# A hybrid decoder step on eight cores: the order of the feed-forward's weight groups and the place of the samples' small products

## The diff under test

- Slots 11 to 15 are reordered on every engine: two of the four state updates of a sample quarter move to the next slot, between and behind q and k; VectorE's scaling, evictions, rotation and gating, ScalarE's first-layer evictions, GpSimd's additions and masks, and SyncE's loads change places. The samples' small convolution moves from VectorE in slot 6 to GpSimd in slot 4.
- The feed-forward's two-block weight group holds blocks 0 and 1 and is worked first; the group that is loaded in single blocks follows as blocks 2 to 5.
- The samples' output product and norm run one to four blocks earlier, and their up products run in nine pieces behind blocks 13 to 21. Both sample banks are handed over at block 21.

```diff
     return d
 
-UP_GROUPS = [(0, 512), (512, 512), (1024, 512), (1536, 512), (2048, 512), (2560, 256)]
+UP_GROUPS = [(256, 512), (768, 512), (1280, 512), (1792, 512), (2304, 512), (0, 256)]
 
 def allocate(nc, es):
...
 def sp_slot(e, G, B, S, F, tau):
     if tau >= 11 and tau < 15:
         sp_store_S(e, G, B, S, F, tau - 11)
-    if tau + 5 < NT + 4:
-        sp_load_x(e, G, B, S, tau + 5)
     if tau == 10:
         e.wait_ge(S["s_prod"], 1)
         sp_load_S(e, G, B, S, 0)
     if 11 <= tau <= 13:
         e.wait_ge(S["d_So"], 16 * (tau - 10))
         sp_load_S(e, G, B, S, tau - 10)
+    if tau + 5 < NT + 4:
+        sp_load_x(e, G, B, S, tau + 5)
     if 1 <= tau < NT - 1:
         e.wait_ge(S["rot"], tau + 1 if tau >= 2 else 1)
         e.dma_start(out=B["tab"][:], in_=G["c_rope"][cols(tau + 1)]).then_inc(S["d_tab"], 16)
...
 
 def pe_slot(e, B, S, F, tau):
     T = tau
-    if tau >= 1:
-        pe_L2(e, B, S, F, tau - 1)
-    if T != 1:
-        pe_qk(e, B, S, F, T)
+    if tau >= 11:
+        pe_qk_half(e, B, S, F, T, 0)
+        if tau < 15:
+            pe_skv(e, B, S, F, tau - 11, 2)
+            pe_skv(e, B, S, F, tau - 11, 3)
+        if tau >= 14:
+            pe_L2(e, B, S, F, tau - 1)
+        pe_qk_half(e, B, S, F, T, 1)
+        if tau < 14:
+            pe_L2(e, B, S, F, tau - 1)
+    else:
+        if tau >= 1:
+            pe_L2(e, B, S, F, tau - 1)
+        if T != 1:
+            pe_qk(e, B, S, F, T)
     if tau >= 1:
         pe_o_kv(e, B, S, F, tau - 1)
     if T == 0:
...
         pe_bg(e, B, S, F, tau)
     pe_scores(e, B, S, F, T)
     if 10 <= tau <= 13:
-        pe_s_group(e, B, S, F, tau - 10)
+        pe_s_out(e, B, S, F, tau - 10)
+        for h in range(2):
+            pe_skv(e, B, S, F, tau - 10, h)
 
 def pe_qk(e, B, S, F, T):
-    e.wait_ge(S["free5"], F.up("5", "x", T))
-    pe_fill(e, S, F, "01", "qk", T)
     for j in range(2):
-        e.wait_ge(S["d_win%d" % j], 16)
-        if T >= 2:
-            e.wait_ge(S["free%d" % j], F.up(str(j), "vg", T - 1))
-        i = pe_in(e, B, S, F, T, j, B["ps%d" % j])
-    i.then_inc(S["full01"], 1)
+        pe_qk_half(e, B, S, F, T, j)
+
+
+def pe_qk_half(e, B, S, F, T, j):
+    if j == 0:
+        e.wait_ge(S["free5"], F.up("5", "x", T))
+        pe_fill(e, S, F, "01", "qk", T)
+    e.wait_ge(S["d_win%d" % j], 16)
+    if T >= 2:
+        e.wait_ge(S["free%d" % j], F.up(str(j), "vg", T - 1))
+    i = pe_in(e, B, S, F, T, j, B["ps%d" % j])
+    if j == 1:
+        i.then_inc(S["full01"], 1)
 
 def pe_scores(e, B, S, F, T):
...
         i.then_inc(S["full5"], 1)
 
-SKV_BANK = ["4", "5", "6", "4"]
-
-
-def pe_s_group(e, B, S, F, g):
+SKV_BANK = ["4", "6", "5", "4"]
+
+
+def pe_s_out(e, B, S, F, g):
     e.wait_ge(S["d_S"], 16 * (g + 1))
     e.wait_ge(S["s_qm"], g + 1)
     pe_fill(e, S, F, "5", "so", g)
...
         for j in range(4):
             i = e.matmul(B["ps5"][0:NS, cols(h)], B["s_QM"][:, h, j, :], B["s_S"][:, j, h, :], start=j == 0, stop=j == 3)
     i.then_inc(S["full5"], 1)
+
+
+def pe_skv(e, B, S, F, g, h):
+    bank = SKV_BANK[h]
     e.wait_ge(S["s_krbf"], 1)
     e.wait_ge(S["s_vg"], g + 1)
-    for h in range(4):
-        bank = SKV_BANK[h]
-        pe_fill(e, S, F, bank, "skv", g, h)
-        e.matmul(B["ps" + bank][:, :], B["s_krbf"][:, cols(h)], B["s_vg"][:, h, :, :], start=True, stop=True
-                 ).then_inc(S["full" + bank], 1)
+    pe_fill(e, S, F, bank, "skv", g, h)
+    e.matmul(B["ps" + bank][:, :], B["s_krbf"][:, cols(h)], B["s_vg"][:, h, :, :], start=True, stop=True
+             ).then_inc(S["full" + bank], 1)
+
+
+def up_place(m):
+
+    return (5, m) if m < 2 else divmod(m - 2, 4)
 
 def up_group(B, m):
-    g, c = divmod(m, 4)
+    g, c = up_place(m)
     return B["wc%d" % g], B["wg%d" % g], c
 
 def wait_up(e, S, m):
 
-    k, c = divmod(m, 4)
+    k, c = up_place(m)
     if k == 0:
         e.wait_ge(S["d_u0%d" % c], 32)
     else:
...
             if s == 0:
                 pe_tail(e, B, S, F, m)
             pe_ffn_bg(e, B, S, F, s, m)
-        if s == 0:
-            pe_s_up(e, B, S, F)
         if s + 1 < NST:
             pe_x(e, B, S, F, NT + 4 * s + 4)
         if s == 0:
...
         for h in range(4):
             i = e.transpose(B["ps7"][:, h * NS:(h + 1) * NS], B["s_proj"][0:NS, cols(4 + h)], B["ident"][0:NS, 0:NS])
         i.then_inc(S["full7"], 1)
-    if (s, m) == (0, 8):
+    if (s, m) == (0, 7):
         e.wait_ge(S["free7"], F.up("7", "srT"))
         e.wait_ge(S["s_hl"], 1)
         pe_fill(e, S, F, "7", "swo")
...
                 i = e.matmul(B["ps7"][:, n * NS:(n + 1) * NS], B["wout"][:, kc, cols(n)], B["s_catT"][:, kc, :], start=kc == 0,
                              stop=kc == 7)
         i.then_inc(S["full7"], 1)
-    if (s, m) == (0, 11):
+    if s == 0 and m in S_UP_WITH:
+        pe_s_up(e, B, S, F, S_UP_WITH[m])
+    if (s, m) == (0, 9):
         e.wait_ge(S["s_sq2"], 1)
         pe_sum(e, B, S, F, "7", "ss2", B["s_sq"])
     if (s, m) == (1, 2):
...
         pe_sum(e, B, S, F, "7", "ss3", B["s_sq"])
 
-def pe_s_up(e, B, S, F):
-
-    e.wait_ge(S["s_h2"], 1)
+S_UP_WITH = {13: (0, 3), 14: (3, 6), 15: (6, 9), 16: (9, 12), 17: (12, 14), 18: (14, 16), 19: (16, 18), 20: (18, 20), 21: (20, 22)}
+
+
+def pe_s_up(e, B, S, F, blocks):
+
+    if blocks[0] == 0:
+        e.wait_ge(S["s_h2"], 1)
+        for bank in ("0", "1"):
+            pe_fill(e, S, F, bank, "su")
     for bank in ("0", "1"):
-        pe_fill(e, S, F, bank, "su")
-        for n in range(NFF):
-            w = up_group(B, n)[int(bank)]
+        for n in range(*blocks):
+            place = up_group(B, n)
             for kc in range(8):
-                i = e.matmul(B["ps" + bank][:, n * NS:(n + 1) * NS], w[:, n % 4, kc, :], B["s_hT"][:, kc, :],
+                i = e.matmul(B["ps" + bank][:, n * NS:(n + 1) * NS], place[int(bank)][:, place[2], kc, :], B["s_hT"][:, kc, :],
                              start=kc == 0, stop=kc == 7)
-        i.then_inc(S["full" + bank], 1)
+        if blocks[1] == NFF:
+            i.then_inc(S["full" + bank], 1)
 
 def pe_s_down(e, B, S, F):
...
     T = tau
     if tau >= 1:
         act_gates(e, B, S, F, tau - 1)
+    if 11 <= tau <= 13:
+        act_L1(e, B, S, F, T)
+    if tau >= 1:
         act_decay(e, B, S, F, tau - 1, c)
-    if T != 1:
+    if T != 1 and not 11 <= tau <= 13:
         act_L1(e, B, S, F, T)
     e.wait_ge(S["full6"], F.up("6", "qkT", T))
     e.activation(B["qkT%d" % (T % 2)][:].rearrange("p a b -> p (a b)"), B["ps6"][:, :].bitcast(BF16), AF.Copy
...
 
 def act_ffn_bg(e, B, S, F, s, m):
-    if (s, m) == (0, 10):
+    if (s, m) == (0, 9):
         e.wait_ge(S["s_x1"], 1)
         e.wait_ge(S["d_gf"], 16)
         e.activation(B["s_sq"][:], B["s_x1"][:], AF.Square).then_inc(S["s_sq2"], 1)
...
 
 def dve_slot(e, B, S, F, tau, c):
     T = tau
-    if tau >= 6:
-        dve_x1(e, B, S, F, tau - 6, 1)
-    if tau >= 2:
+    if 11 <= tau <= 14:
+        if tau < 14:
+            dve_scale(e, B, S, F, tau + 4)
+        for h in (2, 3):
+            dve_s_state(e, B, S, F, tau - 11, h)
+        if tau == 14:
+            dve_scale(e, B, S, F, tau + 4)
+        for half in range(2):
+            dve_x1(e, B, S, F, tau - 6, half)
+        dve_rope(e, B, S, F, T)
         dve_ret(e, B, S, F, tau - 2)
-    if T != 1:
-        dve_scale(e, B, S, F, tau + 4)
-        dve_rope(e, B, S, F, T)
+    else:
+        if tau >= 6:
+            dve_x1(e, B, S, F, tau - 6, 1)
+        if tau >= 2:
+            dve_ret(e, B, S, F, tau - 2)
+        if T != 1:
+            dve_scale(e, B, S, F, tau + 4)
+            dve_rope(e, B, S, F, T)
     if tau >= 1:
         dve_bn(e, B, S, F, tau - 1, c)
         dve_kv(e, B, S, F, tau - 1, c)
...
     if tau not in BG_EARLY:
         dve_bg(e, B, S, F, tau, c)
     if 10 <= tau <= 13:
-        dve_s_group(e, B, S, F, tau - 10)
-    if tau >= 5:
+        dve_s_out(e, B, S, F, tau - 10)
+        for h in (0, 1):
+            dve_s_state(e, B, S, F, tau - 10, h)
+    elif 5 <= tau < 10 or tau >= 14:
         dve_x1(e, B, S, F, tau - 5, 0)
 
...
     if tau == 6:
         e.wait_ge(S["free5"], F.up("5", "ada", 9))
         e.scalar_tensor_tensor(B["gsf"][:], B["modT"][:, 4, :, 16], 1.0, V(B, "g_ffn"), ALU.add, ALU.mult).then_inc(S["gsf"], 1)
-    if tau == 6:
-        dve_s_conv(e, B, S, c)
     if tau == 9:
         o = VFM["b_r"][0]
         e.wait_ge(S["full5"], F.up("5", "sg"))
...
         e.tensor_tensor(B["s_catT"][:, 4:8, :], B["s_a"][:], B["s_gl"][:], ALU.mult).then_inc(S["s_hl"], 1)
 
-def dve_s_group(e, B, S, F, g):
-
-    st, osum = B["s_S"], B["s_proj"][:, 0:512]
+def dve_s_out(e, B, S, F, g):
+
+    osum = B["s_proj"][:, 0:512]
     e.wait_ge(S["full5"], F.up("5", "so", g))
     e.wait_ge(S["s_osum"], g + 1)
     e.tensor_tensor(osum, B["ps5"][0:NS, :], osum, ALU.add).then_inc(S["free5"], 1)
     if g < 3:
         e.wait_ge(S["free5"], F.up("5", "so", g))
         e.nop().then_inc(S["s_osum"], 1)
-    for h in range(4):
```

(60 more changed lines are left out.)

## The computation

```python
h = rmsnorm(x, g_mix) * (1.0 + scale_m) + shift_m
proj = h @ w_in                                   # q, k, v, g_ret, x_lru, g_lru
o, s_ret_new = retention(rotary(q), rotary(k) * d ** -0.5, v, s_ret)
ret_out = silu(g_ret) * groupnorm(o)
xc, s_conv_lru_new = causal_dwconv(x_lru, s_conv_lru, conv_lru_w, conv_lru_b)
hl, s_h_new = rg_lru(xc, s_h, pos, w_r, b_r, w_i, b_i, lam)
x = x + gate_m * (concatenate([ret_out, hl * gelu(g_lru)]) @ w_out)
h = rmsnorm(x, g_ffn) * (1.0 + scale_f) + shift_f
u, gv = h @ w_up_conv, h @ w_up_gate              # 1024 -> 2816 each
uc, s_conv_ffn_new = causal_dwconv(u, s_conv_ffn, conv_ffn_w, conv_ffn_b)
x = x + gate_f * ((gelu(uc) * gv) @ w_down)
y = rmsnorm(x, g_final)
```

## The kernel as it stood

| | before |
|---|---|
| time, median of 3 runs | 929.45 us |
| the profiled execution: its time | 929.51 us |
| its slowest core (core 2): span | 928.0 us |
| the other cores: spans | 913.7 to 921.5 us |
| TensorE busy | 828.6 us (89%) |
| VectorE, ScalarE, GpSimd busy | 560.2, 423.2, 281.3 us |
| mean granted TensorE clock, core 2 | 0.967 |
| granted clock from 500 to 520 us | 0.71 |
| DMA share from 420 to 470, 470 to 510, 530 to 535 us | 1.09, 1.05, 0.00 |
| TensorE waits for up weights (L900) | 2.3 us, once |
| TensorE waits for issue in the samples' up products (L983) | 6.1 us, twice |
| TensorE (L853, L681, L683) waits for VectorE's L1547 and L1554 | 2.7, and 1.1 + 1.0 + 0.7 us |

### Profiler output for the unedited kernel

How to read it: one execution, slowest core, us unless ns; L and a number is a source line. 1 busy time by engine, 2 the same in 40 slices (tenths; PEclk the granted TensorE clock), 3 DMA queues, 4 the chain that set the end, 5 groups by cost and what they waited for, 6 DMA issues and landing times.

```text
span 928.0 us, 16108 instructions; the slowest of 8 cores (913.7 to 928.0 us)
## 1 busy us (share of the span) xinstructions
PE 828.6 (89%) x5188; PEld 413.4 (45%) x5188; DVE 560.2 (60%) x1004; ACT 423.2 (46%) x712; POOL 281.3 (30%) x394
## 2 busy tenths in 40 slices
PE   0557899889989999988998899999999999999996
PEld 0533454445444444443444554444444444444442
DVE  0065778888987787994466124766337662376634
ACT  3024878767875655771333113443225432243410
POOL 4222456545575644551121131120410103200000
PEclk9999999989999999999999699999999999999998
DMA  8999975565645756999999635000350002520011
GB/s 213 171 172 188 189 148 114 110 132 128 183 125 136 201 153 181 192 179 169 208 247 179 124 71 136 23 25 1 80 141 32 24 1 69 123 105 1 1 36 80
DMA packets 52450, 111.05 MB, mean 120 GB/s; under 512 B 10336, under 2 KB 20240, under 8 KB 51088
## 3 DMA queue, kind: packets, MB, share of 16 engines
q0 software_dynamic: 19824, 53.22, 35.8%
q1 hardware_dynamic: 32544, 56.80, 19.1%
HBM read 126.70 MB, written 21.84 MB: 160 GB/s over the span
## 4 chain that ended last, share of the span: by engine, by line
PE 67%; DMA 10%; DVE 9%; issue 6%; POOL 4%; ACT 2%; another core or an unknown queue 1%; DVEq 0%; SPq 0%; POOLq 0%; ACTq 0%
PE ps L900 16%; PE ps L904 16%; PE ps L932 15%; PE ps L655 7%; DMA sb_wada<-w_ada 3%; PE ps L782 3%; DMA sb_wg<-w_upg 3%; PE ps L672 2%; DMA sb_s_S<-st_ret 2%; PE ps L846 2%; POOL sb_h L1827 2%; PE ps L983 1%; DVE sb_m L1352 1%; PE ps L647 1%; DMA sb_xe<-xp 1%
## 5 line engine op out<-in xcount | busy, mean ns | idle before, releaser
L900 PE MATMUL ps<-sb_hT,sb_wc 128*128 128x512 bf16 x704 | 167.9, 382 | 3.4 <-DMA sb_wg<-w_upg 2.3
L904 PE MATMUL ps<-sb_hT,sb_wg 128*128 128x512 bf16 x704 | 166.3, 379 | 0.7 <-DVE sb_aT L1652 0.7
L1642 DVE SCALAR_TENSOR_TENSOR sb_ac<-ps,sb_vfm,sb_ac 128x511 f32<-128x511 f32 (+1 forms) x176 | 131.9, 749 | 49.5 <-ACT sb_ac L1187 33.0
L655 PE MATMUL ps<-sb_win,sb_hT 128*128 128x512 bf16 x512 | 127.9, 406 | 11.4 <-DMA sb_win<-w_in 5.0
L900 PEld LDWEIGHTS ps<-sb_hT,sb_wc 128*128 128x128 bf16 x704 | 68.9, 99 | 86.5 <-issue 6.0
L904 PEld LDWEIGHTS ps<-sb_hT,sb_wg 128*128 128x128 bf16 x704 | 68.0, 98 | 85.8 <-issue 6.0
L932 PE MATMUL ps<-sb_wdn_hi,sb_aT 128*128 128x512 bf16 x448 | 103.1, 382 | 0.0
L1186 ACT ACTIVATE sb_ucar<-ps 128x2 f32<-128x2 f32 x88 | 15.3, 173 | 192.0 <-PE ps L900 191.8
L1827 POOL TENSOR_TENSOR sb_h<-sb_xt,sb_sh_row 128x1024 bf16<-128x1024 f32 x28 | 69.0, 2464 | 60.7 <-DVE sb_xt L1318 44.3
L1678 DVE TENSOR_TENSOR sb_yt<-ps,sb_gate_f 128x512 f32<-128x512 f32 x32 | 21.8, 690 | 107.1 <-PE ps L932 62.5
L655 PEld LDWEIGHTS ps<-sb_win,sb_hT 128*128 128x128 bf16 x512 | 50.8, 103 | 78.9 <-issue 32.9
(11 more groups left out here) (253 smaller groups left out, 1231.8 us busy)
## 6 DMA issues: line engine op xcount, KB each, us to landing
sb_wada<-w_ada POOLq DMA_DIRECT2D x12, 1024.0 KB, 16.7
sb_tab<-c_rope SPq DMA_DIRECT2D x16, 512.0 KB, 9.3
sb_xt<-x_scr SPq DMA_DIRECT2D x16, 512.0 KB, 4.5
yp<-sb_yt SPq DMA_DIRECT2D x15, 512.0 KB, 4.6
sb_xt<-xp SPq DMA_DIRECT2D x12, 512.0 KB, 7.9
sb_win<-w_in POOLq DMA_DIRECT2D x6, 1024.0 KB, 53.3
sb_x1t<-xp POOLq DMA_DIRECT2D x12, 512.0 KB, 6.4
x_scr<-sb_x1t SPq DMA_DIRECT2D x12, 512.0 KB, 7.4
```

The source lines that it names most:

```text
L655: i = e.matmul(ps, hT[:, kc, cols(T % 4)], B["win%d" % j][:, kc, :], start=kc == 0, stop=kc == 7)
L900: i = e.matmul(B["ps" + bu][:, :], wc[:, c, kc, :], B["hT0"][:, kc, :], start=kc == 0, stop=kc == 7)
L904: i = e.matmul(B["ps" + bg][:, :], wg[:, c, kc, :], B["hT0"][:, kc, :], start=kc == 0, stop=kc == 7)
L1642: i = e.scalar_tensor_tensor(ac[:, sh:512], B["ps" + bu][:, 0:512 - sh], B["vfm"][:, o:o + 1], ac[:, sh:512], ALU.mult, ALU.add)
```

## Expected

TensorE was taken to bound the kernel from 380 us on, beside a software DMA queue full until about 520 us. Savings of 16 us less 9 us given back leave 7 us: 922.5 us, range 915 to 930.

## Measured

The edit saved 0.8% of the run time.

The changed kernel took 923.86 us against 929.56 us (medians of 8 runs each); the ratio is 0.992, with a 95% interval of 0.9899 to 0.9941. By the ratio it is faster by 0.8%, some 7 us; the two medians lie 5.7 us apart.

The account below looks back on a forecast made before the run.

Parts of the forecast that it names:

- the wait at block 4 with its slow product: Feed-forward: the 2.3 us wait for block 4's weights and its first product at 3.49 instead of 1.73 go; about 4 us.
- the issue pauses: Samples' up products, 15.6 us in one piece with 6.1 us of pauses: nine pieces should remove the pauses; 6 us saved.
- the slots of the mixer: Slots 11 to 13: slow q and k behind the sample group, and waits for VectorE; 4 of some 8 us saved.
- the first down product at full clock: Prompt's first down product behind the samples' up products: 6.86 us at half clock becomes 4.75; perhaps 2 us saved.
- bank 0: The sample product's bank 0 fills only at block 21, and the first down product needs it free; 2 us lost.
- the last down weights at 520.6 us: They land at 520.6 us, TensorE wants them near 510 to 515; a stall overlapping the other, no size of its own.
- the samples' chain: Copy, store and VectorE's chain behind bank 0 start later; TensorE waits some 5 us at the samples' down product.

Follow-up runs that it names:

- the weights substituted and the convolution out of place: Changed kernel with first-stage down-weight rows 14 to 21 replaced by 6 to 13 and the samples' convolution written to its own tiles; ratio 0.9911 to the kernel before.

## Review

### Why the prediction was right

It said 922.5 us for a measured 923.86, from 16 us saved and 9 us given back. The mechanism is the measured one: TensorE gains, and the transfers at the end of the first feed-forward stage take much of it back. The closeness of the two times is in part luck, as the terms below show.

**The main cause.** TensorE comes about 10 us earlier to the first down product, and the end of the first feed-forward stage takes much of that back, because it is held by DMA transfers, not by TensorE. In the profiled run of the changed kernel its slowest core began the first down product at 509.1 us instead of 521.2, waited 7.6 us in it for the last down weights, which landed at 519.7 us (520.6 before), and came to the second stage at 565.2 us instead of 569.7. So 12.1 us became 4.4. The kernel before first needed those weights 5.8 us after they had landed on that core (0.2 to 5.8 us over the cores, 3.1 in the median), and without an earlier landing that lateness is all that could be won at this place; a part of it went again into the eight matmuls at half clock behind the wait. All eight cores of the changed kernel wait there, 6.0 to 9.1 us, and on all of them the second stage begins 44.6 to 45.8 us behind the landing; before it was 45.2 to 48.9. The other 2.1 us of the 6.5 us between the spans lie in the later stages, which the change leaves alone; there that core waited 2.3 us for GpSimd's additions before and nothing after. They were no part of the forecast.

**What was saved, term by term.** For the wait at block 4 with its slow product 4 us were taken: from the first up product to the end of block 21 core 2 took 100.8 us before and 104.9 after, with 8.6 us of sample products (eight pieces; the ninth lies behind it) in it, so 4.5 us were saved. For the issue pauses 6 us: they are gone on every core. For the slots of the mixer 4 of 8 us: the feed-forward began 3.7 us earlier on core 2 and 4.7 in the median of the cores, at a granted clock of 1.00 instead of 0.93 in two of the slots; new waits of 4.8 us for the samples' states and 4.9 us for ScalarE's copies of the retention's transposed output (over the whole execution; 1.6 and 1.8 before) took part of the rest. For the first down product at full clock 2 us. It was said to have run at half clock before; in fact its 6.86 us went by at a mean granted clock of 0.67, only part of it at half. After the change it did start at full clock, but the wait in its middle put the eight matmuls behind it at half clock, 3.57 instead of 1.73 us, and took that back. On core 2 the first three terms come to 4.5 + 6.1 + 3.7 = 14.3 us of the 16 forecast.

**What was given back.** Named were bank 0 (2 us; it was 2.5 on core 2, while on four cores the first rows of the down weights landed later than the copy and made it 2.7 to 3.4), the last down weights at 520.6 us with TensorE there at 510 to 515 (it was there at 512.2 and they came at 519.7), and the samples' chain (5 us). The last did not show as a wait: the weights' wait was just long enough to cover it, with the activation ready at 528.1 and used from 528.9 us. Leaving the weights out of the wait uncovered it: with the last rows of down weights replaced by others that were there, the kernel stood at 0.9917 of the time before, as the changed kernel's 0.992, and TensorE waited 7 to 9 us for the activation. So the forecast had the two waits and their overlap right, but the price on the wrong one: it gave 5 us to the samples' chain and none to the weights, which cost 7.6. Its 9 us are also 2 us more than the 5 and 2 us that it names; bank and weights together took 10.1. These sizes made up for one another, and that is the lucky part.

**What the pieces were worth.** With the samples' up products put back in one piece, 8.6 us of pauses came back and the kernel took 0.9943 of the time before, against 0.992; the wait for the weights vanished instead on seven cores of eight. So the part with the largest saving on TensorE, 6 us, is worth 1 to 2 us of time by these two ratios and by the cores' mean spans, and the intervals of the ratios overlap. Each of the 16 pauses of the kernel before holds one 16 KB transfer of the queue that the profile calls "instruction" and ends 0.9 to 1.6 us after it, so TensorE seems to wait there for its next instructions.

**What was seen too simply.** The saved time was treated as one sum against one floor. It is a row of loads, each of which takes its part: the mixer's new order alone brought TensorE to the feed-forward 5 us earlier and lost 4.5 us at the weights of block 4 (0.9974), and the feed-forward's part alone lost 4.4 us at the last down weights (0.9981). With both but the samples' up products in one piece, no core waited at block 4, and the mean of the cores' spans was 5.6 us under the kernel before, against 3.9 with the mixer's order alone: the two-block group, whose weights had landed before the feed-forward began, lets more of the mixer's gain through.

**How far the transfers moved.** The floor was taken as fixed at 520.6 us, and on core 2 it nearly was. There the first of the two loads of high down-weight rows was issued 8.0 us earlier (443.3 instead of 451.3 us), took 51.0 us instead of 44.4 and landed 1.4 us earlier; the last was issued at 487.4 us after and at 486.9 before. From the mixer's last output product to the landing the chain holds three transfers in a row, 34, 10 and 32 us, in queues that are full (DMA share 1.02 to 1.08 from 404 to 521 us). But that the landing does not move at all isn't shown. The profiled execution of the kernel before was 4 us quicker than that kernel's usual mean span. Between the run with the old mixer and the new feed-forward and the run with the new mixer and the old feed-forward, on one chip, the landing differs by 5.9 us (520.3 and 514.4, medians of the cores); in all six executions with the new mixer it lies at 514.2 to 516.5. So a part of the kernel's gain, some 4 us by comparing 520.3 with the changed kernel's 516.3 (an estimate from single executions), is most likely that the whole row of transfers comes earlier, and the feed-forward's part lets TensorE be there in time.

In a run in which a store of 176 KB on SyncE's queue was issued some 13 us earlier (median of the cores) it took 24.6 us instead of 14 to 16 and landed 3 to 5 us earlier. The Trainium skill, "Trainium Kernel Development and Optimization", section Key Constraints, says that DMAs from SyncE's, ScalarE's and GpSimd's queues run on the same 16 engines and interleave. The trace agrees: on core 3 of that run the store on SyncE's queue was under way from 492.7 to 518.2 us and the load of the down weights on GpSimd's from 482.1 to 517.1, at a DMA share of 1.14 from 493 to 517 us.

What stays open: what the stage would take if the whole row of transfers were shorter. With the weights substituted and the convolution out of place, the second stage still began at 561.1 us, held by the same store and by the load behind it; a version that moves fewer bytes before 520 us wasn't tried. The halves' intervals are too wide to say whether they give more together than apart, and how much of the gain is the earlier landing would need profiled executions of both kernels at their usual length.

### What to carry to other kernels

Before a saving on the busiest engine is counted, find the next transfer that it waits for or nearly waits for, and when it lands; beyond that moment only a change of the transfer's own chain counts. Look behind the first such wait too: here three stood within a few microseconds of each other, and taking one away mostly changed the name of the wait. Weights that have landed early (here a two-block group) are well used first, where the wait for the next load is nearest. And compare one profiled execution with others of its kernel before reading differences of a few microseconds from it: here the one before was 4 us quicker than usual on average, and the distance from the landing to the next stage was the steadier measure.

### What the runs showed of the hardware

A short store can be slow twice over when the queues are full. On core 2 of the changed kernel the second of the two 176 KB state stores held SyncE's queue 10.3 us with its issue alone and landed 14.1 us after it began, so that the loads of the next tokens started late; the first took 0.6 us to issue.

Moving short matmuls between long ones cost nothing in clock here: behind blocks 13 to 21 TensorE ran up to 48 matmuls of 16 columns between products of 512 columns at a granted clock of 1.00 (470 to 505 us on core 2). The same 352 in one piece, with pauses, ran at a mean of 0.62 (505 to 520 us, core 2 before), and the product behind them at 0.67.

Long rows of short matmuls met pauses that long products did not: all 56 pauses of over 1.5 us that the profile puts down to issue in this stretch, over the eight cores of the kernel before, of the one with the mixer part alone and of the changed one with the up products back in one piece, hold one 16 KB transfer of the "instruction" queue each and end 0.9 to 1.6 us behind it, beside data queues that are full. In the changed kernel such transfers among the pieces went by without a pause.
